# Head 0's tokens copied to PSUM before the queries, and queries and scores kept to PSUM banks 0 to 3

## The edit

ScalarE copies block 0's tokens to PSUM banks 4 to 7 right after it has copied the turned tokens of block 1 out of those banks, ahead of the queries' results. All queries and scores use banks 0 to 3: the queries banks 1, 2, 3 and 1 again, the scores banks 0, 2, 3 and 1 for both blocks, so the second block's scores wait until the first block's have been copied from the same bank, and the last quarter of the queries waits until the first quarter's bank has been read. Head 0's dot products read the tokens from PSUM.

```diff
@@ -54,6 +54,7 @@
 USLOTS, VSLOTS = 4, 8
 DVE_ROWS = (1, 3, 5, 7, 9, 11, 13, 15)
 LAG = 12
+QUERY_BANKS, SCORE_BANKS = (1, 2, 3, 1), (0, 2, 3, 1)
 EPS = 1e-6
 LOWEST = -3.0e38
 
@@ -662,8 +663,10 @@
 
                 def score(b, t):
                     pe.wait_ge(tile_out, 4 + BANKS * L + IN_GROUPS + t + 1)
+                    if b:
+                        pe.wait_ge(scores_out, L * HEADS + t + 1)
                     for hd in range(2 * t, 2 * t + 2):
-                        o = ps[:, 4 * (1 - b) + t, (hd % 2) * SEL:(hd % 2 + 1) * SEL]
+                        o = ps[:, SCORE_BANKS[t], (hd % 2) * SEL:(hd % 2 + 1) * SEL]
                         last = mm(o, qT[:, hd, b * P:(b + 1) * P], subT[:, hd, :], start=True, stop=True)
                     last.then_inc(q_scored, 1)
 
@@ -681,18 +684,20 @@
                 turn_tokens(1)
                 pe.wait_ge(z_copied, BLOCKS * QUARTERS * (L + 1))
                 for q in range(QUARTERS):
-                    query_part(ps[:, 7, 0:P], q, q, 0, second_block, q == 0, False)
-                    query_part(ps[:, 7, P:P + SEQ], q, q, 1, all_tokens, False, q == QUARTERS - 1)\
+                    query_part(ps[:, 1, 0:P], q, q, 0, second_block, q == 0, False)
+                    query_part(ps[:, 1, P:P + SEQ], q, q, 1, all_tokens, False, q == QUARTERS - 1)\
                         .then_inc(query_part_used, 1)
                 for t in range(1, 4):
                     if t > 1:
                         pe.wait_ge(query_in[t - 2], 16 * QUARTERS * (L + 1))
+                    if t == 3:
+                        pe.wait_ge(tile_out, 4 + BANKS * L + IN_GROUPS + 1)
                     for q in range(QUARTERS):
                         m = t * QUARTERS + q
                         if t == 1:
                             pe.wait_ge(raw_in[m], raw_round + 16)
                         for c in range(2):
-                            last = query_part(ps[:, t, c * SEQ:(c + 1) * SEQ], m, q, c, all_tokens,
+                            last = query_part(ps[:, QUERY_BANKS[t], c * SEQ:(c + 1) * SEQ], m, q, c, all_tokens,
                                               q == 0 and c == 0, q == QUARTERS - 1 and c == 1)
                         last.then_inc(query_part_used, 1)
                         if m == QUARTERS:
@@ -962,14 +967,22 @@
                 act.wait_ge(first_scored, L + 1)
                 act.wait_ge(listed, L * BLOCKS * HEADS + 1)
                 copy_scores(ps[:, 0, SEL:2 * SEL].rearrange("p (x n) -> p x n", x=2))
+                def xn_to_psum(b):
+
+                    act.wait_ge(xn_ready, QUARTERS * (L * BLOCKS + b + 1))
+                    a(ps[:, 4 * (1 - b):4 * (1 - b) + 4, :].rearrange("p a n -> p (a n)"), xn[:, b, :], ACT.Copy)\
+                        .then_inc(xn_in_psum, 1)
+
                 query_tokens(1)
+                act.wait_ge(z_copied, BLOCKS * QUARTERS * (L + 1))
+                xn_to_psum(0)
                 for t in range(4):
                     act.wait_ge(query_part_used, L * Q_PARTS + (t + 1) * QUARTERS)
                     if t == 0:
-                        a(qT[:, 0, P:SEQ], ps[:, 7, 0:P], ACT.Copy)
-                        last = a(qT[:, 1, :], ps[:, 7, P:P + SEQ], ACT.Copy)
+                        a(qT[:, 0, P:SEQ], ps[:, 1, 0:P], ACT.Copy)
+                        last = a(qT[:, 1, :], ps[:, 1, P:P + SEQ], ACT.Copy)
                     else:
-                        last = a(qT[:, 2 * t:2 * t + 2, :], ps[:, t, :].rearrange("p (c t) -> p c t", c=2), ACT.Copy)
+                        last = a(qT[:, 2 * t:2 * t + 2, :], ps[:, QUERY_BANKS[t], :].rearrange("p (c t) -> p c t", c=2), ACT.Copy)
                     last.then_inc(tile_out, 1)
                     at = L * Q_GROUPS + t
                     a(freed_by_act[:, at:at + 1], eps_col[:, :], ACT.Copy).then_inc(v_free, VSLOTS // Q_GROUPS)
@@ -982,16 +995,8 @@
                     for t in range(4):
                         act.wait_ge(q_scored, L * HEADS + b * 4 + t + 1)
                         a(scores[:, b, 2 * t:2 * t + 2, :],
-                          ps[:, 4 * (1 - b) + t, :].rearrange("p (h n) -> p h n", h=2), ACT.Copy).then_inc(scores_out, 1)
+                          ps[:, SCORE_BANKS[t], :].rearrange("p (h n) -> p h n", h=2), ACT.Copy).then_inc(scores_out, 1)
                 act.wait_ge(scores_out, (L + 1) * HEADS)
-
-                def xn_to_psum(b):
-
-                    act.wait_ge(xn_ready, QUARTERS * (L * BLOCKS + b + 1))
-                    a(ps[:, 4 * (1 - b):4 * (1 - b) + 4, :].rearrange("p a n -> p (a n)"), xn[:, b, :], ACT.Copy)\
-                        .then_inc(xn_in_psum, 1)
-
-                xn_to_psum(0)
 
                 def block_out(b):
 
@@ -1348,8 +1353,8 @@
                     routing(0, 0, part)
                 dve.wait_ge(xn_ready, BLOCKS * QUARTERS * (L + 1))
                 in_psum = [ps[:, 4 * (1 - b):4 * (1 - b) + 4, :].rearrange("p a n -> p (a n)") for b in range(BLOCKS)]
-                one_head(0, 0, xn[:, 0, :])
                 dve.wait_ge(xn_in_psum, L * BLOCKS + 1)
+                one_head(0, 0, in_psum[0])
                 with dve.Fori(0, 3) as i:
                     one_head(i, 1, in_psum[0])
                     one_head(i, 2, in_psum[0])
```

## The program it belongs to

```python
def peer_ffn(xn, w_q, subkeys, u_tab, v_tab):
    ...
    q = (xt @ w_q).reshape(t, PEER_HEADS, 2, PEER_DKH)
    scores = jnp.einsum('thpk,hpnk->thpn', q.astype(jnp.float32), subkeys.astype(jnp.float32))
    ...
    n_sel = PEER_HEADS * PEER_TOPK
    ...
    def block_fn(args):
        xc, ic, gc = args
        uc = jnp.take(u_tab, ic, axis=0)
        act = gc * jax.nn.gelu(jnp.einsum('cd,ced->ce', xc, uc), approximate=False)
        vc = jnp.take(v_tab, ic, axis=0)
        return jnp.einsum('ce,ced->cd', act, vc)
```

## The kernel as it stood

| | |
|---|---|
| time, median of 3 runs | 3264.19 us (3261.44 to 3264.32) |
| profiled execution | 3262.78 us, span 3260.0 us |
| TensorE busy | 2527.3 us (78%) |
| VectorE busy | 1831.9 us (56%) |
| GpSimd busy | 1476.1 us (45%) |
| ScalarE busy | 592.0 us (18%) |
| moved by DMA | 1203.90 MB, mean 369 GB/s |
| chain that ended last | DMA 58%, of it `peer_u` gathers 57%; PE 27%; issue 9%; DVE 4% |

### Profiler output for the unedited kernel

How to read it: one execution, slowest core, us unless ns; L and a number is a source line. 1 busy time by engine, 2 the same in 40 slices (tenths; PEclk the granted TensorE clock), 3 DMA queues, 4 the chain that set the end, 5 groups by cost and what they waited for, 6 DMA issues and landing times.

```text
span 3260.0 us, 29312 instructions
## 1 busy us (share of the span) xinstructions
PE 2527.3 (78%) x8799; PEld 1456.3 (45%) x8803; DVE 1831.9 (56%) x2780; ACT 592.0 (18%) x1124; POOL 1476.1 (45%) x1229
## 2 busy tenths in 40 slices
PE   8999777777777777777699997777777777777775
PEld 8997633333333333333299875333333333333332
DVE  6522655555555555555468527555555555555545
ACT  4443211111111111110054632111111111111101
POOL 7875443333343333333278755433333433333332
PEclk9999888888888888888899998888888888888888
DMA  7655999999999999999976559999999999999998
GB/s 235 185 183 181 358 403 421 422 422 422 422 422 422 421 422 422 422 422 422 374 219 183 171 187 374 422 422 422 422 422 422 422 422 421 421 422 422 422 422 331
DMA packets 249611, 1203.90 MB, mean 369 GB/s; under 512 B 24404, under 2 KB 108740, under 8 KB 117828
## 3 DMA queue, kind: packets, MB, share of 16 engines
q0 software_dynamic: 147456, 1073.81, 79.5%
q1 hardware_dynamic: 102084, 129.18, 12.6%
HBM read 1200.81 MB, written 2.10 MB: 369 GB/s over the span
## 4 chain that ended last, share of the span: by engine, by line
DMA 58%; PE 27%; issue 9%; DVE 4%; ACT 1%; POOL 1%; POOLq 0%; DVEq 0%; SPq 0%; ACTq 0%
DMA proj<-in_peer_u,experts 57%; PE ps L724 7%; PE ps L497 5%; PE ps L499 5%; PE ps L498 5%; PE ps L659 3%; DVE proj L1330 2%; DMA vring<-in_peer_v,experts 1%; PE ps L491 1%; POOL vring L439 1%; DVE proj L1203 0%; DVE dots L1330 0%; PE ps L652 0%; ACT xn L744 0%; DMA h<-in_x 0%
## 5 line engine op out<-in xcount | busy, mean ns | idle before, releaser
L724 PE MATMUL ps<-vring,scratch 128*128 128x512 f32 x3968 | 1785.6, 612 | 690.0 <-ACT scratch L957 679.6
L724 PEld LDWEIGHTS ps<-vring,scratch 128*128 128x128 f32 x3968 | 776.1, 197 | 1699.5 <-issue 1653.7
L1330 DVE CUSTOM_DVE_ANT_0 proj<-proj,ps 128x2048 f32<-128x2048 f32 x448 | 1024.7, 2287 | 886.3 <-DMA proj<-in_peer_u,experts 885.0
L423 POOL DMA_INDIRECT proj<-in_peer_u,experts x512 | 499.4, 975 | 1128.7 <-DVE dots L1330 863.5
L439 POOL DMA_INDIRECT vring<-in_peer_v,experts x512 | 500.3, 977 | 505.7 <-PE ps L724 320.9
L402 POOL TENSOR_TENSOR w_low<-raw,w_high 128x1024 fp32r<-128x1024 f32 x192 | 472.2, 2465 | 124.5 <-ACT w_high L781 123.5
L781 ACT ACTIVATE w_high<-raw 128x1024 fp32r<-128x1024 f32 x192 | 204.0, 1065 | 285.3 <-PE ps L499 285.1
L497 PE MATMUL ps<-zT_high,w_high 128*128 128x256 f32 x896 | 254.9, 285 | 0.0
L498 PE MATMUL ps<-zT_low,w_high 128*128 128x256 f32 x896 | 253.5, 283 | 0.0
L499 PE MATMUL ps<-zT_high,w_low 128*128 128x256 f32 x896 | 253.5, 283 | 0.0
L1330 DVE CUSTOM_DVE_ANT_0 proj<-proj,xn 128x2048 f32<-128x2048 f32 x64 | 146.7, 2292 | 119.4 <-DMA proj<-in_peer_u,experts 119.2
(11 more groups left out here) (174 smaller groups left out, 1570.0 us busy)
## 6 DMA issues: line engine op xcount, KB each, us to landing
raw<-in_ev_w_in SPq DMA_DIRECT2D x64, 512.0 KB, 3.7
raw<-in_od_w_in SPq DMA_DIRECT2D x64, 512.0 KB, 3.7
raw<-in_ev_w_out SPq DMA_DIRECT2D x32, 512.0 KB, 4.2
vring<-in_peer_w_q SPq DMA_DIRECT2D x32, 512.0 KB, 4.7
raw<-in_od_w_out SPq DMA_DIRECT2D x32, 512.0 KB, 4.1
proj<-in_peer_u,experts POOLq DMA_INDIRECT x512, 16.7
vring<-in_peer_v,experts POOLq DMA_INDIRECT x512, 17.9
h<-in_x SPq DMA_DIRECT2D x2, 1024.0 KB, 5.9
```

Of the source, the lines that this page charges most:

```text
L423: g.indirect_dma_start(out=uslot[j % USLOTS], out_offset=None, in_=peer_u.rearrange("l e d -> (l e) d"), in_offset=bass.IndirectOffsetOnAx ...
L724: last = mm(ps[:, 4 * b + q, :], diag[:, j, :], vslot[j % VSLOTS][:, q * BANK:(q + 1) * BANK], start=False, stop=False)
L1330: v.tensor_tensor_reduce(out=slot, in0=slot, in1=tokens, scale=1.0, scalar=0.0, op0=ALU.mult, op1=ALU.add, accum_out=dots[:, j:j + 1]).the ...
```

## Timing with the edit

The kernel needs nearly the same time, 0.17% less.

The changed kernel takes 3257.52 us (median of 20 runs, 3253.39 to 3259.24), the kernel before 3263.53 us (20 runs, 3256.95 to 3266.7) in the same series. The ratio is 0.9983, with a 95% interval of 0.9977 to 0.9989: about 5.6 us off 3263.5, between 3.6 and 7.5 us. The profiled execution of the changed kernel took 3254.89 us, its span is 3252.8 us.

The account below looks back on a forecast made before the run. Expert-table rows bound each layer's expert-phase start, transfers the later phase. Layer 0's 2.1 us plus layer 1's 0.5 us made 2.6 us, 3264.2 - 2.6 = 3261.6; expected 3261.5 us, range 3257.5 to 3265, 8 times in 10.

Parts of the forecast that it names:

- The mechanism: Head 0's last-row gather issue: 3.02 us beside an SBUF-only dot product, against a mean of 975 ns; removing the stall saves 2.1 us.
- most of the stall is worth nothing: Most other gather issues beside head 0 do not matter: queries on TensorE free the value ring's slots, at unmoved times.
- The copy of the tokens: Copying tokens into PSUM moves into more than 10 us of ScalarE's idle time, so it does not matter.
- the second block's scores did not wait for their banks: Waits for the second block's scores in shared banks are four copies behind and should not bind.
- Dot products that read PSUM beside the queries: Strongest opposing case: TensorE's query stage, some 55 us, 10% longer in both layers, 3275 us; slower by over 0.2%: 0.06.
- the term for layer 1: Layer 1's last dot product starts 0.53 us after VectorE was free, so no more than about 0.5 us can be won.
- 2.1 us in layer 0: Layer 0's last row, its weights and all later gathers come 2.1 us earlier, and this reaches the end.
- TensorE's clock: Follow-up rival, layer 1 mixer's start: much gain is clock; 64 products take 7.4 or 10.0 us, time follows by 2.6 us.

## Afterwards

### Why the prediction was right, and which of its terms was mis-sized

**The mechanism held.** The prediction put the gain down to one gather issue per layer, that of head 0's last row: GpSimd needs 3.02 us for it while VectorE runs a dot product with both inputs in SBUF, and 0.94 us while the same dot product reads its tokens from PSUM. This is the main cause, and one run shows it by itself: with only the one dot product beside that issue, in each layer, reading PSUM, and the other 15 of head 0 reading SBUF, the kernel took 3258.14 us, 0.9983 of the time before (3262.91 us beside it), the same ratio as the whole change. With all of head 0's dot products put back to SBUF, and the early copy and the new banks kept, it took 3263.68 us, a ratio of 1.0. What the row's delay holds up is a chain: its dot product, the gelu, the weights, TensorE's first sums and the value gathers behind them. The later phase moves a fixed amount at 421 to 422 GB/s, so little of what this chain loses should be made up: between the profiles before and after, the first value gather behind layer 0's head 0 parted by 2.81 us, and TensorE's first products of layer 1 by 3.24 us. The rest of the work adds a scatter of a microsecond or more: in a pair of kernels, without and with the change, that keep TensorE at work with products of zeros in its idle gap ahead of layer 1, these two were 2.76 and 1.92 us.

The page "SBUF — State Buffer" of the Trainium skill says in its section "Who interferes with whom" that a VectorE instruction with two SBUF inputs contends with a GpSimd instruction that reads SBUF. Its section "SBUF: two separate sides" says that whichever of the two starts first has the shared ports for its whole instruction, while the other blocks. The trace of the kernel before agrees: the issue of the last row, of 3.02 us, began 0.09 us after a dot product of 2.29 us and ended 0.82 us after it, and the next two, of 2.18 and 2.14 us, each ended 0.81 us after theirs, all close to the 0.94 us of a free one.

**That most of the stall is worth nothing held too.** The change took 28 us off GpSimd's busy time and 6 us off the kernel's. The kernel with one dot product from PSUM kept GpSimd at 1476.0 us busy and still had the gain. The other stalled issues around head 0 come ahead of a wait for a slot that the queries free, or fetch rows of head 1 that nobody needs yet.

**No cost appeared.** A dot product takes 2288 ns from PSUM, 2287 before. The queries kept their pace: the four quarters' results were read from PSUM at 329.9, 344.1, 357.9 and 371.7 us before and at 329.9, 344.2, 358.0 and 371.8 us after. The copy of the tokens takes 1.88 us in ScalarE's idle time at 319 us, and the second block's scores did not wait for their banks, being copied 0.86 us apart in both kernels. Dot products that read PSUM beside the queries might have slowed TensorE, to some 3275 us; that did not come.

**The size was off, above all in the term for layer 1.** The forecast was 2.1 us in layer 0 and at most 0.5 us in layer 1, 2.6 us in all and 3261.5 us. Measured were 3257.52 us, about 5.6 us less by the ratio and twice the forecast gain. That this lies in the range of 3257.5 to 3265 us, by 0.02 us, is luck. The half microsecond was read off a single execution, where the last row of layer 1 happened to come 7.67 us after its issue, so that VectorE had waited only 0.53 us for it. That is one of two ways in which a stalled row comes. In another profile with the stall, that of the kernel before with the products of zeros, it came after 9.73 us, and the stretch behind the queries was 2.76 us longer in layer 1 than with the change, and 2.57 us longer in layer 0. The change in layer 1 alone gained 2.9 us by the medians, in layer 0 alone 1.9 us, each with an uncertainty of nearly 3 us. So the main evidence for layer 1 is the profiles: where the row comes late it costs some 2.6 to 2.9 us in either layer, and two of them make about 5.5 us. In layer 0, too, it was more than the 2.1 us of the stall: the last dot product came 2.58 us earlier against its issue. Why the late row loses more than the stall is not shown.

**TensorE's clock is no main cause.** Between the profiles before and after, 2.6 us lie in 64 products at the start of layer 1, which took 9.96 us at a granted clock of 0.50 in part, and 7.38 us at full clock. With small products of zeros in the idle gap ahead of them they took 7.38 us with and without the change, and the two kernels so filled took 3255.34 and 3260.79 us, still 5.45 us apart by the medians and 4.1 us by the means. The clock made the pair of profiles look further apart (7.2 us of span) than the medians are. A share of a microsecond or two in the 5.6 us is not excluded.

**What stays open.** What decides whether a stalled row comes early or late is not shown. The speed of the transfers alone doesn't tell: in the early case of layer 1 of the kernel before they ran at 324 and 205 GB/s in the 4 us from 2016 us on, as low as in the late case of its layer 0 (242, 340 and 246 GB/s). In the profiles it was half and half, which makes 3 us over both layers; the medians ask for the late case in most executions, and eight samples can't settle that share.

### What to carry to other kernels

Where gathers are issued by GpSimd, look at what VectorE reads meanwhile: with both inputs in SBUF an issue beside it took up to 3 us instead of 0.94 us. Count only the issues whose row the next stage waits for; here one dot product per layer in PSUM was worth as much as sixteen. And where a profile shows that a row came just in time, look at the same stage in another execution before calling its margin small.

### What the runs showed of the hardware that was not expected

- The same stalled issue (3.01 to 3.03 us) delivered its row after 7.40 to 8.28 us or after 9.73 to 10.33 us, with nothing in between in eight cases. Unstalled, it was 7.33 to 7.61 us. In the late case of layer 0 of the kernel before, the transfers ran at 242, 340 and 246 GB/s for 6 us; in one early case, the kernel with the change in layer 1 alone, they ran short once and were back at 401 GB/s 2 us later:

```profile
392.00:394.00 2.00, 0.00 (x0) 0.00 (x0) 2.00 (x1) 0.00 (x0) 1.70 (x2) 0.50 0.56 152
394.00:396.00 2.00, 0.00 (x0) 0.00 (x0) 1.85 (x3) 0.00 (x0) 1.70 (x2) 0.50 0.96 401
```

- Fourteen products of zeros, 3.21 us in a gap of TensorE of about 3.8 us, made both kernels 2.1 to 2.2 us faster by the medians, with the 64 products behind the gap at full clock in both profiles (7.38 us, and 9.96 us in the profile before).
